# Ring slots of the expert gathers counted from each token tile, and the sums read two picks later

## The chip, the cores and the metric

The kernel runs on one core of one Trainium2 chip. The metric is the device time of one execution in microseconds (us), as the median of several executions. The profile is of one execution; its times are counted from the start of the profiled span.

## What is computed

One layer of a decoder for a prompt of 1024 tokens and 64 sample tokens. The change lies in the last part, the PEER retrieval: each token picks 128 experts (8 heads x 16), and for each the row `u` is multiplied with the token's vector and the row `v` is added, weighted by the result. The rest of the reference (normalised input projection, mLSTM memory, dilated attention, output projection) comes before it.

```python
def block(xblk):
    ...
    gate = jax.nn.softmax(fv, axis=-1)
    act = jax.nn.gelu(jnp.einsum('nd,nhkd->nhk', xblk, u_tab[eidx]), approximate=False)
    return jnp.einsum('nhk,nhkd->nd', (gate * act).astype(xblk.dtype), v_tab[eidx])
```

## The kernel before, in words

The kernel has four stages, one after the other. The first three end near 1030 us; stage 3, the rest of the time, is what the change touches.

**Tiles and picks.** Stage 3 goes over the tokens in tiles of 128 (one token for each partition): `NT` = 8 tiles of the prompt, numbers 0 to 7, with `PICKS` = 128 picks each, and tile 8, which packs the 64 sample tokens on 128 partitions with `HALF` = 64 picks. That is 8 x 128 + 64 = 1088 picks. For each pick c of tile i every engine does its part, in a program written out by Python loops (nothing of it is a loop on the chip):

- GpSimd (POOL) gathers for each partition one row of `experts`, 2048 numbers in f32 (`u` and `v` together), so 1 MB for a pick, into one of the `N_SLOTS` = 6 slots of `ring` (L1325). Ahead of the issue it waits until the pick that used this slot last has been added up (semaphore `summed`), and for pick 0 of a tile also until the tile's indices are there (`idx_next`, or `idx_packed` for tile 8).
- VectorE (DVE) waits for the slot and multiplies and sums the `u` half with `h2_of`: the dot (L1700). It counts up `dots`.
- ScalarE (ACT) makes gelu of the dot (L1525), scales it by the gate (L1526) and spreads it over a diagonal matrix (L1529), which has four buffers. It counts up `diag`.
- TensorE (PE) multiplies the diagonal with the `v` half and accumulates in two banks of `psum` over all the tile's picks (L1435): two matmuls, which the profile shows as four passes. It counts up `summed`, and that releases the slot.

**Between tiles.** PE's pick 0 starts the sums anew in the same two banks, and so waits until ACT has read the tile's sums out: `read_sums`, two copies of L1516, counted up in `acc_read`. Which pick of the next tile ACT does it ahead of is the constant `C_ACC`. DVE finishes the tile's result at picks 5 and 6 of the next tile (`C_Y`), SyncE (SP) stores it after that and then loads the next `x1`.

**Beside the picks.** During the picks of tile i the engines also prepare tile n = i + 1 (`search`: output projection, norm, queries, scores, top 16, indices) and the sample attention (`sample`), at fixed pick numbers. The indices of the next tile are ready at pick 121 (`C_PLACE` + 14, L1617), for tile 8 at pick 122 (`C_EARLY`). When they are, SP loads the rows `mixed` for the tile after (L1240).

**Slots before.** The slot of a pick is its number over all tiles, modulo 6 (`slot_of`). 128 is not a multiple of 6, so a tile starts at another slot each time, and each gather waits for the pick six before it, across the tiles too: pick 0 of a tile waits for pick 122 of the tile before it, pick 1 for 123, pick 5 for 127.

Of the kernel before, what the change touches and what calls it, by code (L numbers as in the profile page):

```python
# [53 lines left out]
PICKS = HEADS * TOPK  # L54
# [140 lines left out]
def layer(nc, ins, outs):  # L195

    with ExitStack() as ctx:
        mem = ctx.enter_context(nc.sbuf_tensor("mem", [P, MEM], F32))
        psum = ctx.enter_context(nc.psum_tensor("psum", [P, 8, 512], F32))
        sig = Signals(nc)  # L200
        scratch = {
            "mod": nc.dram_tensor("mod_rows", [NC9, 6 * D], F32),
            "bias": nc.dram_tensor("bias_rows", [H_B, LTAB], F32),
            "qkv": nc.dram_tensor("qkv_rows", [NTOK, 3 * W_B], F32),
            "mix": nc.dram_tensor("mix_rows", [NTOK, D], F32),
            "x1": nc.dram_tensor("x1_rows", [NTOK, D], F32),
        }
        small = Region(mem, 0, END_SMALL)
        table = small.take(N_CONST)
        const = {k: table[:, a:a + n] for k, (a, n) in PLACE.items()}  # L210
        const["qk_gain"] = small.take(2 * HD)
        const["gate_bias"] = small.take(2 * H_A)
        const["mo_gain"] = small.take(W_A)
        const["att_gain"] = small.take(W_B)
        const["conv"] = small.take(CONV_W + 1, 8)
        with nc.Block() as block:
            stage0(nc, block, sig, mem, psum, const, table, ins, scratch)
        sig.retire(keep=("w_in_in",))
        with nc.Block() as block:
            stage1(nc, block, sig, mem, psum, const, ins, outs, scratch)  # L220
        sig.retire(keep=("cache_out",))
        with nc.Block() as block:
            stage2(nc, block, sig, mem, psum, const, ins, outs, scratch)
        sig.retire()
        with nc.Block() as block:
            stage3(nc, block, sig, mem, psum, const, ins, outs, scratch)
# [907 lines left out]
C_TURN, C_TURNED, C_OUT, C_X1, C_SQ, C_H2, C_TURN2 = 1, 4, 7, 14, 20, 23, 27  # L1134
C_Q, C_QCOPY, C_SCORE, C_BEST = 33, 37, 39, 43
C_PLACE = 107
C_ACC, C_Y, C_EARLY = 0, 5, 122
HALF = PICKS // 2
N_SLOTS = 6

# [6 lines left out]
def stage3(nc, block, sig, mem, psum, const, ins, outs, scratch):  # L1147
# [12 lines left out]
    ring = work.take(N_SLOTS, 2, D)  # L1160
# [20 lines left out]
    diag = work.take(4, P)  # L1181
# [4 lines left out]
    s_blocks = s_probs[:, 0:4 * HD].rearrange("p (b e) -> p b e", b=4)  # L1186
    s_sq = s_probs[:, 4 * HD:5 * HD]
    s_rows = ring[0:NS, 0].rearrange("p a n -> p (a n)")[:, 0:2 * W_B]

    def slot_of(i, c):  # L1190
        return (i * PICKS + c) % N_SLOTS

    def round_of(i, c):
        return (i * PICKS + c) // N_SLOTS

    def step_at(i, c):

# [16 lines left out]
    def each(tile):  # L1214

        tile(None, 0)
        for i in range(NT):
            tile(i, i + 1)
        tile(NT, None)

    def packed(i):
        return i == NT

    def picks_of(i):
        return HALF if packed(i) else PICKS
# [86 lines left out]
    @block.gpsimd  # L1312
    def _(pool):
        def tile(i, n):
            if i is None:
                return
            for c in range(picks_of(i)):
                s = slot_of(i, c)
                before = i * PICKS + c - N_SLOTS
                if i == 0 and c == 0:  # L1320
                    pool.wait_ge(sig["s_rows_ps"], 1)
                if c == 0:
                    pool.wait_ge(sig["idx_packed"] if packed(i) else sig["idx_next"], 1 if packed(i) else i + 1)
                pool.wait_ge(sig["summed"], PICKS + max(before + 1, 0))
                pool.indirect_dma_start(out=ring[:, s].rearrange("p a n -> p (a n)"), out_offset=None, in_=ins["experts"][:, :],  # L1325
                                        in_offset=bass.IndirectOffsetOnAxis(ap=idx_of[:, i % 2, c:c + 1], axis=0)).then_inc(sig[f"slot{s}"], 16)

        each(tile)

    @block.tensor  # L1330
    def _(pe):
# [96 lines left out]
        def tile(i, n):  # L1428
            for c in range(picks_of(i)):
                if i is not None:  # L1430
                    if c == 0:
                        pe.wait_ge(sig["acc_read"], 2 * i)
                    pe.wait_ge(sig["diag"], i * PICKS + c + 1)
                    for half in range(2):
                        mm = nc.tensor.matmul(psum[:, half], diag[:, c % 4], ring[:, slot_of(i, c), 1, half * 512:(half + 1) * 512], start=c == 0, stop=c == picks_of(i) - 1)  # L1435
                    mm.then_inc(sig["summed"], 1)
                if n is not None:
                    search(n, c)
                sample(i, c)
            if i is None:  # L1440
                pe.wait_ge(sig["s_rows_in"], 16)
                for m in range(2):
                    for j in range(4):
                        tr = nc.tensor.transpose(psum[:, 6 + m, j * NS:(j + 1) * NS], s_rows[:, m * W_B + j * P:m * W_B + (j + 1) * P], ident[0:NS, 0:NS])
                tr.then_inc(sig["s_rows_ps"], 1)

        each(tile)

    @block.scalar
# [97 lines left out]
    def _(dve):  # L1547
# [87 lines left out]
        def pack(n, chain):  # L1635

            chain.wait()
            dve.wait_ge(sig["idx_next"], n + 1)
            chain.step(v.tensor_copy(gate_of[NS:, n % 2, 0:HALF], gate_of[NS:, n % 2, HALF:]))
            v.tensor_copy(idx_of[NS:, n % 2, 0:HALF], idx_of[NS:, n % 2, HALF:]).then_inc(sig["idx_packed"], 1)  # L1640

        def finish_y(i, chain, phase):
            r = out_rows(i)
            if phase == 0:
                dve.wait_ge(sig["acc_read"], 2 * i + 2)
                dve.wait_ge(sig["gate2_in"], 16 * (i + 1))
                chain.step(v.tensor_tensor(scaled[0:r], scaled[0:r], mod_a[0:r], ALU.mult))
            else:
                dve.wait_ge(sig["x1_back"], 16 * (i + 1))
                chain.wait()  # L1650
                v.tensor_tensor(scaled[0:r], scaled[0:r], x1[0:r], ALU.add).then_inc(sig["y"], 1)
# [42 lines left out]
        def tile(i, n):  # L1694
            for c in range(picks_of(i)):
                if i is not None:
                    s = slot_of(i, c)
                    dve.wait_ge(sig[f"slot{s}"], 16 * (round_of(i, c) + 1))
                    row = ring[:, s, 0]
                    v.tensor_tensor_reduce(row, row, h2_of[:, i % 2], 1.0, 0.0, ALU.mult, ALU.add, dots[:, c:c + 1]).then_inc(sig["dots"], 1)  # L1700
                if i and c in (C_Y, C_Y + 1):
                    finish_y(i - 1, chain, c - C_Y)
                if n is not None:
                    search(n, c, chain)
                    if c == C_EARLY and packed(n):
                        pack(n, chain)
                sample(i, c)
            if n is None:
                finish_y(i, chain, 0)
                finish_y(i, chain, 1)  # L1710

        v.memset(dots, 0.0).then_inc(sig["summed"], PICKS)
        v.memset(s_qbd, 0.0).then_inc(sig["s_qbd_fill"], 1)
        each(tile)


# [75 lines left out]
```

## Time and profile before

| | |
|---|---|
| median of 3 runs | 4015.59 us (4015.55 to 4018.9) |
| profiled execution, its own time | 4015.55 us |
| its span | 4013.6 us |
| PE, DVE, ACT, POOL busy share of the span | 83%, 60%, 37%, 30% |
| HBM rate over the span | 364 GB/s |

The profiled execution is one of the three runs shown, and 0.04 us from their median. Busy shares are averages over stages with different limits. The profile has a second table with the span in 40 slices of 100 us; slices 14 to 40 are nearly all stage 3.

### The profile page before, as it was taken

What the parts mean: (1) busy time and instruction counts of PE and PEld (TensorE: products, weight loads), DVE (VectorE), ACT (ScalarE), POOL (GpSimd) and SP (SyncE); (2) the same over time, 40 slices, a digit from 0 to 9 for tenths busy, and PEclk for the clock granted to TensorE, in tenths of its full rate; (3) what the DMA queues carried; (4) which work ended last, traced back from release to release, by engine and by line L of the source; (5) the groups of instructions that cost most, each with busy time, mean ns of one, the idle gap of its engine ahead of it and who ended that gap; (6) DMA issues with size and microseconds to landing.
All of it is one profiled execution on the core that took longest, in us unless ns stands there. A gap on an engine that the chain in (4) does not pass through costs nothing.

```text
span 4013.6 us, 38733 instructions
## 1 busy us (share of the span) xinstructions
PE 3345.9 (83%) x12560; PEld 1695.1 (42%) x12560; DVE 2396.1 (60%) x5540; ACT 1492.0 (37%) x4321; POOL 1203.1 (30%) x1157
## 2 busy tenths in 40 slices
PE   4999997675589789888978988897888888779877
PEld 2656664354244235334423433442343344235322
DVE  0355553355567747856774775576477557747854
ACT  0243443471333433433333333333333333433333
POOL 0000001100343334433343343344334343434432
PEclk6799998798799999999999999999999999999999
DMA  7234545803799999999999999999999999999998
GB/s 308 96 142 177 199 142 184 261 25 156 302 418 419 408 415 419 415 415 418 404 415 418 414 419 414 407 419 412 414 406 419 416 416 417 395 356 415 416 408 357
DMA packets 202644, 1392.18 MB, mean 347 GB/s; under 512 B 25526, under 2 KB 26358, under 8 KB 57410
## 3 DMA queue, kind: packets, MB, share of 16 engines
q0 software_dynamic: 164064, 1175.62, 71.8%
q1 hardware_dynamic: 36362, 197.92, 13.5%
q10 hardware_dynamic: 2016, 16.16, 1.0%
q8 instruction: 100, 1.64, 0.2%
q14 instruction: 102, 0.84, 0.1%
HBM read 1362.56 MB, written 98.33 MB: 364 GB/s over the span
## 4 chain that ended last, share of the span: by engine, by line
DMA 39%; PE 22%; DVE 9%; ACT 5%; issue 2%; POOL 0%; SPq 0%; ACTq 0%; POOLq 0%; DVEq 0%
DMA mem<-in_experts,mem 38%; PE psum L1435 17%; DVE mem L1700 5%; PE psum L1355 2%; PE psum L1373 2%; ACT mem L1529 2%; ACT mem L1526 1%; DVE mem L1630 1%; DVE mem L1629 1%; DMA mem<-mod_rows 1%; ACT mem L1525 1%; DVE mem L1633 1%; ACT L1525 0%; PE psum L1423 0%; DVE mem L1589 0%
## 5 line engine op out<-in xcount | busy, mean ns | idle before, releaser
L1435 PE MATMUL psum<-mem 128*128 128x512 f32 x4352 | 2140.4, 621 | 478.4 <-ACT mem L1529 474.1
L1700 DVE CUSTOM_DVE_ANT_0 mem<-mem 128x1024 f32<-128x1024 f32 x1088 | 1330.2, 1223 | 1024.5 <-DMA mem<-in_experts,mem 1013.2
L1325 POOL DMA_INDIRECT mem<-in_experts,mem x1088 | 1163.3, 1069 | 2058.0 <-PE psum L1435 1754.8
L1435 PEld LDWEIGHTS psum<-mem 128*128 128x128 f32 x4352 | 768.3, 193 | 1527.4 <-ACT mem L1529 840.1
L1525 ACT ACTIVATE mem<-mem 128x1 f32<-128x1 f32 x1088 | 220.4, 203 | 1771.1 <-DVE mem L1700 1770.3
L1529 ACT ACTIVATE mem<-mem 128x128 f32<-128x128 f32 x1088 | 436.8, 401 | 35.6
L1373 PEld LDWEIGHTS psum<-mem 128*128 128x128 f32 x2304 | 301.3, 193 | 128.8 <-issue 124.0
L541 PE MATMUL psum<-mem 128*128 128x512 f32 (+3 forms) x864 | 339.0, 543 | 2.1 <-DVE mem L664 1.2
L1526 ACT ACTIVATE mem<-mem 128x1 f32<-128x1 f32 x1088 | 320.2, 294 | 35.4
L1373 PE MATMUL psum<-mem 128*128 128x128 f32 x2304 | 304.6, 277 | 2.4 <-ACT mem L1459 0.7
L541 PEld LDWEIGHTS psum<-mem 128*128 128x128 f32 (+1 forms) x864 | 148.6, 189 | 163.3 <-issue 161.8
L443 POOL DMA_DIRECT2D qkv_rows<-mem x9 | 5.1, 563 | 568.3 <-DVE mem L787 519.7
L1629 DVE MAX8 mem<-mem 128x8 f32<-128x128 f32 (+1 forms) x432 | 146.4, 339 | 12.7
L572 PE MATMUL psum<-mem 128*128 128x128 f32 (+1 forms) x1152 | 149.1, 297 | 0.0
L572 PEld LDWEIGHTS psum<-mem 128*128 128x128 f32 x1152 | 146.2, 211 | 1.0 <-issue 0.2
L1630 DVE FIND_INDEX8 mem<-mem 128x8 uint32<-128x128 f32 (+1 forms) x432 | 143.1, 331 | 0.0
L1355 PE MATMUL psum<-mem 128*128 128x512 f32 x288 | 136.0, 599 | 7.0 <-DMA mem<-in_w_out 7.0
L1101 DVE CUSTOM_DVE_ANT_0 mem<-psum,mem 128x128 f32<-128x128 f32 (+7 forms) x64 | 48.5, 757 | 104.0 <-PE psum L959 80.0
L1700 DVE DVE_READ_ACCUMULATOR2_ANT mem<- 128x1 f32 x1088 | 89.6, 82 | 0.0
L1355 PEld LDWEIGHTS psum<-mem 128*128 128x128 f32 x288 | 55.3, 192 | 76.7 <-issue 76.7
L1383 PEld LDWEIGHTS psum<-mem 128*128 128x128 f32 x288 | 53.4, 190 | 73.1 <-issue 72.6
L258 PE MATMUL psum<-mem 128*32 128x512 f32 x192 | 34.1, 796 | 49.1 <-DMA mem<-in_w_ada 49.0
(262 smaller groups left out, 2113.3 us busy)
## 6 DMA issues: line engine op xcount, KB each, us to landing
out_k_s<-in_cache_k SPq DMA_DIRECT2D x8, 4080.0 KB, 17.9
out_v_s<-in_cache_v SPq DMA_DIRECT2D x8, 4080.0 KB, 29.8
mem<-in_keys_t SPq DMA_DIRECT2D x40, 512.0 KB, 8.5
mem<-in_vals SPq DMA_DIRECT2D x40, 512.0 KB, 8.1
mem<-mod_rows SPq DMA_DIRECT2D x34, 512.0 KB
mem<-in_experts,mem POOLq DMA_INDIRECT x1088, 10.9
mem<-in_w_ada POOLq DMA_DIRECT2D x16, 1024.0 KB, 6.5
mem<-in_w_in ACTq DMA_DIRECT2D x8, 1796.0 KB, 30.5
```

What stands on the lines that cost most here:

```text
L541: mm = nc.tensor.matmul(psum[0:rows, bank, at:at + n], h_t[:, k, 0:rows], w_in[:, k, col:col + n], start=k == 0, stop=k == KD - 1)
L572: mm = nc.tensor.matmul(psum[:, c // 4, c % 4 * P:c % 4 * P + rows], w_in[:, k, O_QK + c * P:O_QK + (c + 1) * P], h_t[:, k, 0:rows], start ...
L1325: pool.indirect_dma_start(out=ring[:, s].rearrange("p a n -> p (a n)"), out_offset=None, in_=ins["experts"][:, :], in_offset=bass.Indirect ...
L1355: mm = nc.tensor.matmul(psum[:, 3 + half], turned[:, k], w_out[:, k, half * 512:(half + 1) * 512], start=k == 0, stop=k == KD - 1)
L1373: mm = nc.tensor.matmul(psum[:, 5, j % 4 * P:j % 4 * P + P], w_q[:, k, j * NKEY:(j + 1) * NKEY], turned[:, k], start=k == 0, stop=k == KD - 1)
L1435: mm = nc.tensor.matmul(psum[:, half], diag[:, c % 4], ring[:, slot_of(i, c), 1, half * 512:(half + 1) * 512], start=c == 0, stop=c == pic ...
L1525: chain.link(a.activation(weight[:, c:c + 1], dots[:, c:c + 1], ACT.Gelu))
L1526: chain.link(a.activation(weight[:, c:c + 1], weight[:, c:c + 1], ACT.Copy, scale=gate_of[:, i % 2, c:c + 1]))
L1529: a.activation(diag[:, c % 4], spread, ACT.Copy, scale=weight[:, c:c + 1]).then_inc(sig["diag"], 1)
L1629: chain.link(v.max(values[:, at:at + 8], src))
L1630: chain.step(v.max_index(places[:, at:at + 8], values[:, at:at + 8], src))
L1700: v.tensor_tensor_reduce(row, row, h2_of[:, i % 2], 1.0, 0.0, ALU.mult, ALU.add, dots[:, c:c + 1]).then_inc(sig["dots"], 1)
```

## The change

The slot of a pick becomes its number within the tile, modulo 6. Every tile starts at slot 0. The round of a slot is counted with `uses`, the number of picks of a whole tile that use it (22 for slots 0 and 1, 21 for slots 2 to 5), and `last_use` is the last pick of a tile in each slot: 126, 127, 122, 123, 124, 125. The first six gathers of a tile wait for these picks of the tile before. From pick 6 on each gather waits for the pick six before it, as it did. `C_ACC` goes from 0 to 2: ACT reads the sums of the tile before ahead of pick 2 and no more ahead of pick 0.

```diff
-C_ACC, C_Y, C_EARLY = 0, 5, 122
+C_ACC, C_Y, C_EARLY = 2, 5, 122
...
-    def slot_of(i, c):
-        return (i * PICKS + c) % N_SLOTS
-
-    def round_of(i, c):
-        return (i * PICKS + c) // N_SLOTS
+    uses = [len(range(s, PICKS, N_SLOTS)) for s in range(N_SLOTS)]
+    last_use = [s + N_SLOTS * (uses[s] - 1) for s in range(N_SLOTS)]
...
-                s = slot_of(i, c)
-                before = i * PICKS + c - N_SLOTS
+                s = c % N_SLOTS
+
+                before = c - N_SLOTS if c >= N_SLOTS else last_use[s] - PICKS
...
-                pool.wait_ge(sig["summed"], PICKS + max(before + 1, 0))
+                pool.wait_ge(sig["summed"], i * PICKS + PICKS + before + 1)
...
-                        mm = nc.tensor.matmul(psum[:, half], diag[:, c % 4], ring[:, slot_of(i, c), 1, half * 512:(half + 1) * 512], start=c == 0, stop=c == picks_of(i) - 1)
+                        mm = nc.tensor.matmul(psum[:, half], diag[:, c % 4], ring[:, c % N_SLOTS, 1, half * 512:(half + 1) * 512], start=c == 0, stop=c == picks_of(i) - 1)
...
-                    s = slot_of(i, c)
-                    dve.wait_ge(sig[f"slot{s}"], 16 * (round_of(i, c) + 1))
+                    s = c % N_SLOTS
+                    dve.wait_ge(sig[f"slot{s}"], 16 * (i * uses[s] + c // N_SLOTS + 1))
```

## Rows read from the trace of the kernel before

**Rows 1.** The page's head, PE's row and the 40 slices of the DMA engines.

```profile
span 4013.6 us, 38733 instructions
...
PE 3345.9 (83%) x12560; PEld 1695.1 (42%) x12560; DVE 2396.1 (60%) x5540; ACT 1492.0 (37%) x4321; POOL 1203.1 (30%) x1157
...
DMA  7234545803799999999999999999999999999998
```

**Rows 2.** Busy time in three stretches; last columns: PE clock, DMA share, GB/s.

```profile
3478.00:3480.00 2.00, 2.00 (x4) 0.86 (x3) 0.76 (x2) 0.90 (x3) 1.56 (x1) 0.59 0.05 18
3838.03:3852.99 14.96, 11.34 (x25) 4.18 (x25) 8.54 (x13) 6.37 (x20) 6.35 (x7) 1.00 1.01 420
1040.00:4000.00 2960.00, 2521.88 (x8156) 1164.61 (x8155) 1915.64 (x4247) 1127.15 (x3611) 1157.59 (x1082) 0.98 1.01 411
```

**Rows 3.** Waits from tile 1 on: total us, times, longest.

```profile
PEld psum L1435 <- ACT mem L1516: 20.4, 7, 2.9
ACT mem L1516 <- PE psum L1435: 17.0, 8, 2.5
```

**Rows 4.** Timeline of POOL, last tile boundary: gathers of picks 0 and 4.

```profile
3828.11 1.99 POOL L1325 DMA_INDIRECT mem<-in_experts,mem  x1 [2.05 <-PE psum L1435]
...
3837.58 0.94 POOL L1325 DMA_INDIRECT mem<-in_experts,mem  x1 [1.55 <-PE psum L1435]
```

**Rows 5.** Timeline of PE, same boundary: picks 126 and 127.

```profile
3835.33 1.98 PE L1435 MATMUL psum<-mem 128*128 128x512 f32 x4 [0.51 <-ACT mem L1529]
3837.83 1.98 PE L1435 MATMUL psum<-mem 128*128 128x512 f32 x4 [0.52 <-ACT mem L1529]
```

**Rows 6.** Timeline of DVE, same boundary: dots of picks 127, 0 and 2.

```profile
3835.54 1.23 DVE L1700 CUSTOM_DVE_ANT_0 mem<-mem 128x1024 f32<-128x1024 f32 x1 [1.27 <-DMA mem<-in_experts,mem]
...
3838.03 1.23 DVE L1700 CUSTOM_DVE_ANT_0 mem<-mem 128x1024 f32<-128x1024 f32 x1 [1.26 <-DMA mem<-in_experts,mem]
...
3843.02 1.23 DVE L1700 CUSTOM_DVE_ANT_0 mem<-mem 128x1024 f32<-128x1024 f32 x1 [1.26 <-DMA mem<-in_experts,mem]
```

**Rows 7.** Timeline of ACT, same boundary: the sums read, pick 2's diagonal.

```profile
3839.85 1.08 ACT L1516 ACTIVATE mem<-psum 128x512 f32<-128x512 f32 x2 [2.07 <-PE psum L1435]
...
3844.85 0.40 ACT L1529 ACTIVATE mem<-mem 128x128 f32<-128x128 f32 x1
```

**Rows 8.** Timeline of SP, first boundary: its issue after the indices.

```profile
1367.84 0.33 SPq L1240 DMA_DIRECT2D mem<-mix_rows  x1
```

**Rows 9.** Timeline of POOL and DVE where the DMA queues ran dry, boundary of tiles 6 and 7.

```profile
3477.92 1.64 POOL L1325 DMA_INDIRECT mem<-in_experts,mem  x1 [5.53 <-PE psum L1435]
...
3481.18 0.95 POOL L1325 DMA_INDIRECT mem<-in_experts,mem  x1 [1.62 <-PE psum L1435]
...
3484.27 1.22 DVE L1700 CUSTOM_DVE_ANT_0 mem<-mem 128x1024 f32<-128x1024 f32 x1 [2.94 <-DMA mem<-in_experts,mem]
...
3487.55 0.94 POOL L1325 DMA_INDIRECT mem<-in_experts,mem  x1 [0.78 <-PE psum L1435]
3489.14 1.22 DVE L1700 CUSTOM_DVE_ANT_0 mem<-mem 128x1024 f32<-128x1024 f32 x1 [3.63 <-DMA mem<-in_experts,mem]
```

**Rows 10.** Timeline of POOL and DVE in tile 0: picks 19 and 20.

```profile
1079.14 0.94 POOL L1325 DMA_INDIRECT mem<-in_experts,mem  x1 [2.17 <-PE psum L1435]
...
1082.58 1.88 POOL L1325 DMA_INDIRECT mem<-in_experts,mem  x1 [2.50 <-PE psum L1435]
...
1084.90 1.23 DVE L1700 CUSTOM_DVE_ANT_0 mem<-mem 128x1024 f32<-128x1024 f32 x1 [0.15 <-DMA mem<-in_experts,mem]
...
1088.92 1.22 DVE L1700 CUSTOM_DVE_ANT_0 mem<-mem 128x1024 f32<-128x1024 f32 x1 [2.18 <-DMA mem<-in_experts,mem]
```

**Rows 11.** Timeline of PE after pauses: in tile 2, and tile 0's start.

```profile
1798.29 9.79 PE L1435 MATMUL psum<-mem 128*128 128x512 f32 x16 [4.45 <-ACT mem L1529]
...
1038.64 5.59 PE L1435 MATMUL psum<-mem 128*128 128x512 f32 x8 [39.27 <-ACT mem L1529]
```

**Rows 12.** Busy time in the stretch after the first of these pauses.

```profile
1796.90:1803.70 6.80, 5.41 (x7) 2.32 (x8) 3.73 (x6) 2.94 (x10) 0.94 (x1) 0.50 1.01 423
```

## The prediction

> **What bounds the kernel now.** I read the page's head and its 40 slices first. Over the whole span PE is busiest (83%), but that is an average over four stages. From slice 14 on, where the gathers run, the DMA engines show 9 tenths in every slice but the last [rows 1]. The table of stretches makes that exact: from 1040 to 4000 us the DMA share is 1.01 at 411 GB/s, while PE is busy 2521.88 of 2960 us [rows 2]. So stage 3 is bound by moving 1088 gathers of 1 MB. In a stretch with nothing but gathers the rate is 420 GB/s [rows 2], and 1.049 MB at that rate is 2.50 us: the spacing of the dots on DVE (from 3835.54 to 3838.03 is 2.49, and the next two picks take 4.99 [rows 6]). I call 2.49 us the beat.
>
> The last boundary, of tiles 7 and 8, is the cleanest, so the working is done there. The reader is to see that the beat doesn't notice the boundary: pick 127 has its dot at 3835.54, pick 0 at 3838.03, and DVE waits for DMA before each [rows 6]. ACT's reading of the sums does cost a wait (ACT 17.0 us for PE over 8 boundaries, PE's weight loads 20.4 us for ACT [rows 3]), but it lies beside the stream of gathers: the ring holds some 10 us of transfers issued ahead (pick 0 issued at 3828.11, dot at 3838.03 [rows 4, 6]).
>
> **The change, part by part.** There are 8 boundaries (tiles 0|1 to 7|8). At tile 0's start all waits are met by the initial count of `summed`, before and after. From pick 6 of a tile on, the gathers wait for what they waited for. The waits of POOL are as many as before, and so are all instructions. What differs is this.
>
> *Step 1, the issue of picks 0 and 1.* Pick 0 used to wait for pick 122; now for 126. Pick 1 waits for 127. Picks 2 to 5 wait for 122 to 125, done long before, but they stand behind pick 1 in POOL's order. POOL does nothing but gathers in this stage, so nothing else is queued behind the wait. PE ends pick 126 at 3835.33 + 1.98 = 3837.31 [rows 5]. The gather that waited for it before, pick 4, was issued at 3837.58, 0.27 later [rows 4, 5]. Pick 0 also carries the wait for the indices, and its idle time before is 2.05 us against 1.55 [rows 4], so I add 0.5: issue at 3838.1. That is 2.55 us after the dot of pick 127, whose transfer was the last one in the queue. So the DMA queue runs dry at every boundary.
>
> *Step 2, from an issue on a dry queue to the dot.* The trace has one place where the queue did run dry: between 3478 and 3480 us the DMA share is 0.05 [rows 2]. The gather issued at 3477.92 has its dot at 3484.27, 6.35 us later; the next, issued at 3481.18 with 512 KB of other loads among it, takes 7.96 [rows 9]. In tile 0 pick 20, issued at 1082.58 when only one gather was ahead of it, took until 1088.92, 6.34 us; pick 19 took 5.76 (1079.14 to 1084.90) [rows 10]. I take 6.35, between ends of 5.76 and 7.96. So pick 0's dot comes at 3838.1 + 6.35 = 3844.45 and not at 3838.03: 6.4 us later (5.8 to 8.0). Pick 1, issued at 3839.81 + 0.27 = 3840.1, could have its dot at 3846.4; the beat behind pick 0 gives 3846.9, so it adds nothing. Picks 2 to 5 are issued behind it at POOL's 0.94 us each [rows 4] and a little between them, so faster than the beat, and follow in the beat, until 3856.9 for pick 5.
>
> For this term the Trainium skill has a formula (DMA: Bandwidth & Descriptors, Anatomy of one DMA — SWDGE): about 2.0 us fixed and bytes / 436e3. That gives 4.4 us for 1 MB, and with it step 2 would cost 4.5 us and the eight boundaries 36. The rows here, at 5.76 to 7.96 us from issue to dot, are longer, and the sum goes by them.
>
> *Step 3, the sums read at pick 2 instead of pick 0.* Pick 1's diagonal is ready 2.23 us after its dot (pick 2 before: dot 3843.02, diagonal from 3844.85 for 0.40 [rows 6, 7]), at 3849.1. Then ACT reads the sums, 1.08 us [rows 7], and PE may start pick 0 at 3850.3. It has been idle since 3839.8, so for 10.5 us. After a pause of 4.45 us the granted clock was 0.50, so 1.2 GHz, for 6.8 us [rows 12], and four picks took 9.79 us where four single ones take 4 x 1.98 = 7.9 [rows 5, 11]; after the long idle before tile 0 two picks took 5.59 instead of 4.0 [rows 11]. So a restart costs 1.6 to 1.9 us or a little more; I take 1.8, all on pick 0. PE then ends pick 0 at 3850.3 + 1.98 + 1.8 = 3854.1, and pick 6 is issued at 3854.4. At that time little is left in the queue. Its dot can come 6.35 later, at 3860.7; in the beat it would be 3844.45 + 6 x 2.49 = 3859.4. That is 1.3 us lost again. Without the clock's fall it would be 3858.9, in time with 0.5 to spare. Pick 7 is issued some 2 us after pick 6 and keeps the beat, if the clock is back by then; if not, another 1 us. ACT reading later, by itself, stands in nobody's way: DVE wants the sums at pick 5.
>
> *Nothing fills the gap.* SP's load of `mixed` goes out once, when the indices are there at pick 121 (1367.84 at the first boundary [rows 8]), so six beats, 15 us, ahead of the dot of pick 127, and the stores and loads of the next tile wait for pick 6. The lost time isn't recovered later either: for the rest of a tile the DMA share is 1.01 already [rows 2], and a gather can't go faster than the beat.
>
> *Sum.* 6.4 + 1.3 = 7.7 us per boundary, times 8 = 61.7. One boundary (6|7) is disturbed already: pick 0's dot was at 3489.14; pick 4, which waits for 126, was issued at 3487.55, so pick 0 would go out at 3488.05 and its dot come at 3494.4, 5.3 us later and not 6.4. That takes off 1.1. The sum is 60.5, on the profiled execution's 4015.55: 4076 us. That execution is the median of the runs within 0.04 us.
>
> **The rivals.**
>
> *A, the forecast:* a dry queue at each boundary, and a second loss behind the slow restart of PE: 4066 to 4094. Low end: 6.4 and little of the second. High end: 6.4 + 1.3 and a further 2 (pick 7 late, or an answer above 6.35), times 8 = 78.
>
> *B, the first loss alone:* PE's restart doesn't reach the ring. With answers of 5.76 to 6.35 us: 8 x 5.8 - 1.1 = 45 to 8 x 6.4 - 1.1 = 50, so 4061 to 4066. It speaks for it that at full clock pick 6 is 0.5 us in time; against it, that PE slowed after every pause like this that I found.
>
> *C, a dry queue answers faster than any row:* the two places of 6.35 were not wholly idle ones. The least that rows allow is POOL's 0.94 and the transfer of 2.49 [rows 4, 6], 3.4 us: 8 x (2.55 + 3.4 - 2.49) = 28, so from 4043 to 4061. By the formula of the Trainium skill quoted above (DMA: Bandwidth & Descriptors, Anatomy of one DMA) it would be 4015.6 + 36 - 1, about 4051; no row of the trace is as short.
>
> *D, worse:* each first answer takes 7.96 us, as the one row of 7.96, and pick 7 is late too: 8 x (8.0 + 1.3 + 1) = 82 and more, 4098 to 4115. But that row had other loads among it.
>
> *E, no change:* the ring catches up within the tile's remaining 300 us. For this the DMA engines would have to be idle somewhere in a tile; at a share of 1.01 they are not [rows 2]. 4008 to 4024.
>
> *F, faster:* the read of the sums stands on the path at each boundary, and moving it behind two picks takes that away: up to the 17.0 to 20.4 us of rows 3, so 3995 to 3999. It decides only if pick 0's gather is in time anyway, so if the queue doesn't run dry. The dots in the beat across the boundary speak against it [rows 6].
>
> **How the numbers follow.** Chances: A 0.62, B 0.17, C 0.08, D 0.06, E 0.04, F 0.03. The likeliest gives 4076. The range of 8 in 10 takes A and most of B: 4060 to 4094. A difference of 0.2% is 8 us and about what a measurement of this kernel tells from none; slower takes A to D, 0.93, within 0.2% is E, 0.04, faster is F, 0.03.
>
> **What would show it.** Step 1: POOL's issue of pick 0 follows PE's end of pick 126, after some 12 us of idle time where it has 2.05 now, and the stretch behind the dot of pick 127 shows a DMA share far under 1. Step 2: the dot of pick 0 comes 8.9 us after that of 127 and picks 1 to 5 in the beat; if it comes 11 us after, D; if 7, C. Step 3: PE pauses 10 us, its clock shows 0.50 at the restart, and pick 6's dot is 3.8 us after pick 5's; if 2.5, B. I am wrong altogether if DVE's wait for DMA at the boundaries doesn't grow, or if it grows and shrinks by as much later in the tile, above all where the search runs.

## The result, and the profile after

The changed kernel takes 4086.6 us (median of 4, 4084.18 to 4087.81) against 4017.24 us for the kernel before on the same chip (median of 4, 4015.55 to 4020.08). The ratio is 1.0171, with a 95% interval of 1.0153 to 1.0188: slower by 1.7%, 69 us. The forecast was 4076 us and a range of 4060 to 4094. The profiled execution of the changed kernel took 4085.36 us.

The page's head, PE's row and the 40 slices of the DMA engines, as in [rows 1]:

```profile
span 4083.3 us, 38733 instructions
...
PE 3370.9 (83%) x12560; PEld 1709.7 (42%) x12560; DVE 2396.1 (59%) x5540; ACT 1493.6 (37%) x4321; POOL 1213.5 (30%) x1157
...
DMA  7244545722999999999999999999999999999998
```

The instructions are as many as before and DVE's busy time is the same, 2396.1 us. So the 69.7 us that the span has grown are waits. The 40 slices can't show them: a slice is 102 us, and a dry time of 4.5 us leaves it at 9 tenths. The table of stretches can (columns as in [rows 2]): the first is ahead of pick 0's data at the last boundary, the second while it arrives, the third PE's restart, the fourth all of stage 3:

```profile
3897.00:3901.50 4.50, 3.92 (x8) 1.35 (x8) 1.23 (x2) 0.92 (x4) 0.94 (x1) 1.00 0.05 9
3901.50:3905.40 3.90, 0.05 (x1) 0.00 (x0) 0.07 (x1) 0.00 (x0) 2.81 (x3) 0.82 0.98 349
3912.30:3915.60 3.30, 3.30 (x4) 1.34 (x5) 1.53 (x4) 1.33 (x5) 0.00 (x0) 0.50 1.01 425
...
1040.00:4070.00 3030.00, 2541.68 (x8158) 1175.36 (x8159) 1917.16 (x4251) 1129.33 (x3614) 1167.97 (x1082) 0.96 0.99 402
```

For 4.5 us the DMA share is 0.05 at 9 GB/s; over the stage, from 1040 us on, it went from 1.01 to 0.99 and from 411 to 402 GB/s. Now the same boundary on the timelines, POOL (picks 0, 1, 2 and 6), PE (126, 127, and the restart), DVE (127, 0, 1, 2, 5, 6) and ACT (the sums), as [rows 4 to 7]:

```profile
3899.84 0.94 POOL L1322 DMA_INDIRECT mem<-in_experts,mem  x1 [12.03 <-PE psum L1432]
3901.82 0.94 POOL L1322 DMA_INDIRECT mem<-in_experts,mem  x1 [1.05 <-PE psum L1432]
3903.06 0.94 POOL L1322 DMA_INDIRECT mem<-in_experts,mem  x1 [0.30 <-issue]
...
3916.18 0.94 POOL L1322 DMA_INDIRECT mem<-in_experts,mem  x1 [7.57 <-PE psum L1432]
```

```profile
3897.08 1.98 PE L1432 MATMUL psum<-mem 128*128 128x512 f32 x4 [0.51 <-ACT mem L1526]
3899.56 1.98 PE L1432 MATMUL psum<-mem 128*128 128x512 f32 x4 [0.50 <-ACT mem L1526]
3912.13 14.04 PE L1432 MATMUL psum<-mem 128*128 128x512 f32 x25 [10.58 <-ACT mem L1513]
```

```profile
3897.28 1.23 DVE L1697 CUSTOM_DVE_ANT_0 mem<-mem 128x1024 f32<-128x1024 f32 x1 [1.25 <-DMA mem<-in_experts,mem]
3905.33 1.23 DVE L1697 CUSTOM_DVE_ANT_0 mem<-mem 128x1024 f32<-128x1024 f32 x1 [6.82 <-DMA mem<-in_experts,mem]
3908.87 1.22 DVE L1697 CUSTOM_DVE_ANT_0 mem<-mem 128x1024 f32<-128x1024 f32 x1 [2.31 <-DMA mem<-in_experts,mem]
3911.37 1.22 DVE L1697 CUSTOM_DVE_ANT_0 mem<-mem 128x1024 f32<-128x1024 f32 x1 [1.26 <-DMA mem<-in_experts,mem]
...
3918.84 1.26 DVE L1697 CUSTOM_DVE_ANT_0 mem<-mem 128x1024 f32<-128x1024 f32 x1 [1.24 <-DMA mem<-in_experts,mem]
...
3923.18 1.23 DVE L1697 CUSTOM_DVE_ANT_0 mem<-mem 128x1024 f32<-128x1024 f32 x1 [1.94 <-DMA mem<-in_experts,mem]
```

```profile
3911.01 1.06 ACT L1513 ACTIVATE mem<-psum 128x512 f32<-128x512 f32 x2
```

The reader is to see four things. POOL stands 12.03 us before pick 0, where it stood 2.05 [rows 4]. The dot of pick 0 comes 8.05 us after that of 127, where it came 2.49 after [rows 6]. The dot of pick 1 comes 3.54 us after that, more than a beat. And pick 6, issued after PE's pause of 10.58 us, comes 4.34 us after pick 5.

From the starts of the dots one can add this up over the 8 boundaries: the spacing of two dots less the beat of 2.49 us. The first column is the time of the very first dot, so what the stages before did; it went from 1033 to 1042 us over all the profiles of this study, about as much as runs of one kernel differ by. The last two columns are large in the kernel before too: SP's loads and stores share the DMA engines there (74.72 MB between 1150 and 4013 us; at 420 GB/s that is an estimated 178 us).

| excess over the beat, us, sum of 8 boundaries | first dot at | pick 0 | pick 1 | picks 2-5 | pick 6 | picks 7-12 | rest of stage |
|---|---|---|---|---|---|---|---|
| before | 1036.3 | 2.4 | 0.1 | 1.2 | 0.0 | 45.5 | 210.1 |
| changed | 1038.9 | 44.3 | 8.5 | 0.9 | 15.7 | 46.7 | 210.5 |
| difference | 2.6 | 41.9 | 8.4 | -0.3 | 15.7 | 1.2 | 0.4 |

The differences add up to 69.9 us, within rounding the growth of the span. Nothing is given back in the rest of the tiles (0.4 us).

### The profile page after: what moved, and what is told of

Same layout as the page of the kernel before. It is cut to its first block, busy times and chain, and to the rows that moved or that the text cites. A ratio compares the mean times of both kernels' runs of the same rounds, so it can differ in the third digit from the quotient of the medians.

```text
span 4083.3 us, 38733 instructions
## 1 busy us (share of the span) xinstructions
PE 3370.9 (83%) x12560; PEld 1709.7 (42%) x12560; DVE 2396.1 (59%) x5540; ACT 1493.6 (37%) x4321; POOL 1213.5 (30%) x1157
## 3 DMA queue, kind: packets, MB, share of 16 engines
q8 instruction: 100, 1.64, 0.2%
## 4 chain that ended last, share of the span: by engine, by line
DMA 39%; PE 22%; DVE 9%; ACT 6%; issue 2%; POOL 0%; SPq 0%; ACTq 0%; DVEq 0%; POOLq 0%
DMA mem<-in_experts,mem 38%; PE psum L1432 18%; DVE mem L1697 5%; PE psum L1370 2%; ACT mem L1526 2%; PE psum L1352 1%; ACT mem L1523 1%; DVE mem L1627 1%; DVE mem L1626 1%; DMA mem<-mod_rows 1%; ACT mem L1522 1%; DVE mem L1630 1%; ACT L1522 1%; PE psum L1420 0%; ACT L1461 0%
## 5 line engine op out<-in xcount | busy, mean ns | idle before, releaser
L1432 PEld LDWEIGHTS psum<-mem 128*128 128x128 f32 x4352 | 777.4, 195 | 1585.1 <-ACT mem L1526 810.7
L1370 PEld LDWEIGHTS psum<-mem 128*128 128x128 f32 x2304 | 305.4, 195 | 128.4 <-issue 123.6
L572 PEld LDWEIGHTS psum<-mem 128*128 128x128 f32 x1152 | 146.2, 211 | 1.0 <-issue 0.2
L1352 PEld LDWEIGHTS psum<-mem 128*128 128x128 f32 x288 | 55.3, 192 | 76.5 <-issue 76.5
L1380 PEld LDWEIGHTS psum<-mem 128*128 128x128 f32 x288 | 53.9, 192 | 70.4 <-issue 67.8
```

The costliest lines, as they stand in the source:

```text
L572: mm = nc.tensor.matmul(psum[:, c // 4, c % 4 * P:c % 4 * P + rows], w_in[:, k, O_QK + c * P:O_QK + (c + 1) * P], h_t[:, k, 0:rows], start ...
L1352: mm = nc.tensor.matmul(psum[:, 3 + half], turned[:, k], w_out[:, k, half * 512:(half + 1) * 512], start=k == 0, stop=k == KD - 1)
L1370: mm = nc.tensor.matmul(psum[:, 5, j % 4 * P:j % 4 * P + P], w_q[:, k, j * NKEY:(j + 1) * NKEY], turned[:, k], start=k == 0, stop=k == KD - 1)
```

## The experiments

Ten kernels were run, in three groups; each group shares its runs of the kernel before (medians 4019.07, 4018.53 and 4016.77 us).

**The two halves of the change, apart.** First the changed kernel with the sums read where they were:

```diff
-C_ACC, C_Y, C_EARLY = 2, 5, 122
+C_ACC, C_Y, C_EARLY = 0, 5, 122
```

> The changed kernel with the sums read ahead of pick 0 again; slots and waits as changed. Theory: the changed kernel's 69 us are a dry DMA queue at each boundary (8 x 6.7, of which pick 0 has 5.6 and pick 1 has 1.1) and a second loss at pick 6 (8 x 2), which comes from PE starting pick 0 only after pick 1's diagonal. With the read at pick 0, PE starts some 5 us earlier and pick 6's gather is in time: 4017 + 54 = 4071 us, and pick 6's dot 2.5 us after pick 5's where the changed kernel has 3.4 to 5.0. Rival: the second loss comes from the slots or from the drained ring itself, whoever reads the sums: 4087 us, no change.

Measured: 4067.71 us, ratio 1.0118 (1.0103 to 1.0134). So 49 us of the 69 stay and some 20 go (18.9 by the two medians, 20.7 by what each lies above its own runs of the kernel before). Pick 6's excess is 0.4 us over the 8 boundaries, and those of picks 0 and 1 stay (46.6 and 8.8). PE, POOL (pick 6) and DVE (picks 5 and 6) at the last boundary:

```profile
3895.38 4.81 PE L1432 MATMUL psum<-mem 128*128 128x512 f32 x6 [6.24 <-ACT mem L1526]
```

```profile
3899.40 1.87 POOL L1322 DMA_INDIRECT mem<-in_experts,mem  x1 [3.12 <-PE psum L1432]
```

```profile
3906.72 1.23 DVE L1697 CUSTOM_DVE_ANT_0 mem<-mem 128x1024 f32<-128x1024 f32 x1 [1.26 <-DMA mem<-in_experts,mem]
3909.22 1.23 DVE L1697 CUSTOM_DVE_ANT_0 mem<-mem 128x1024 f32<-128x1024 f32 x1
```

Pick 6 is now issued 7.3 us ahead of pick 5's dot, in the changed kernel 2.7 us ahead, and the beat holds. PE pauses here too (6.24 us) and restarts slowly (six passes in 4.81 us, where picks 126 and 127 took 1.98 for four), but early enough.

Then the kernel before with only the later read (`C_ACC` 0 to 2):

> The kernel before with only the later read of the sums (ahead of pick 2); slots and waits of before. Theory: the ring is full, pick 6's gather goes out 2 us later or, if PE's clock falls in the pause of about 4 us, 4 us later than before; its dot can then come 0 to 1.4 us behind the beat. So 4017 to 4028 us. Rival: the read at pick 0 stood on the path, and moving it gives time back: 4000 us.

Measured: 4037.28 us, ratio 1.0040 (1.0027 to 1.0054), so 18 us and outside of what I expected. The later read costs about the same, 18 to 20 us, with a full ring and with a drained one. In the full ring little of it shows at pick 6 (3.6 us) and most at picks 7 to 12: 67.5 us where the kernel before has 45.5. (The profiled execution took 4044.3 us, 7 more than the median, so its excesses are large.) PE at one boundary, and the stretch of its restart:

```profile
2812.86 6.28 PE L1435 MATMUL psum<-mem 128*128 128x512 f32 x8 [3.97 <-ACT mem L1516]
```

```profile
2812.90:2816.60 3.70, 3.70 (x5) 1.63 (x6) 1.68 (x4) 1.56 (x6) 0.00 (x0) 0.50 0.90 372
```

A pause of 3.97 us is followed by a clock of 0.50, and two picks take 6.28 us. What follows is late for several picks.

**How long POOL waits: a dose.** The kernel before, with pick 0's gather waiting for a later pick (2 more: 124, 3 more: 125, 4 more: 126):

```diff
+                late = {0: 2}.get(c, 0) if i else 0
-                pool.wait_ge(sig["summed"], PICKS + max(before + 1, 0))
+                pool.wait_ge(sig["summed"], PICKS + max(before + 1 + late, 0))
```

> The kernel before; pick 0's gather waits for pick 124 of the tile before and not for 122. Everything else as before. Theory of the dry queue: pick 0 is issued 2.4 us ahead of the dot of pick 127; with an answer of 5.5 us from issue to dot it comes 0.6 us behind the beat, so 5 us in all, with 6.35 us it is 12: 4018 to 4029 us. If every late beat of the issue cost a beat (rival: the ring's depth is all in use), it would be 8 x 5 = 40 us, 4057.

> The kernel before; pick 0's gather waits for pick 125. With 124 it cost 8 us, with 126 it cost 44. From the traces of these runs: issue 2.55 us before, and 2.55 us after the dot of pick 127, answer 5.4 to 5.8 us. So for 125 the issue is 0.05 us after that dot, pick 0's dot 5.6 us after it instead of 2.5: 8 x 3.1 = 25 us, and 0 to 1 us more for each pick 1: 4044 to 4052 us. Rival, the loss is not set by the answer of a dry queue: anything else, as 4027 or 4062.

> The kernel before; pick 0's gather waits for pick 126 of the tile before, as in the changed kernel, but slots rotate as before, pick 1 doesn't wait for 127, and the sums are read ahead of pick 0. Theory of the dry queue: pick 0's dot comes 8.1 us after that of pick 127 and not 2.5, so 8 x 5.6 = 45 us and up to 1.1 more for each pick 1: 4061 to 4071 us. Together with the run that waits for 124 the loss is not in proportion to the beats waited (2 beats nearly nothing, 4 beats all of it). Rival: the slots that restart at each tile are what costs; then this run is at 4017 us.

| pick 0 waits for | issue, us after the dot of 127 | answer (issue to dot) | measured | ratio |
|---|---|---|---|---|
| 122 (before) | -8.7 to -9.2 | 11.2 to 11.7 | 4019.07, 4016.77 | |
| 124 | -2.6 | 5.5 to 6.0 | 4027.26 | 1.0022 (1.0012 to 1.0032) |
| 125 | 0.1 | 6.6 to 6.9 | 4053.83 | 1.0084 (1.0071 to 1.0098) |
| 126 | 2.6 | 5.5 to 5.7 | 4062.80 | 1.0108 (1.0093 to 1.0124) |

(Issue and answer at boundaries 1 to 6.) Two beats later cost 8 us, four beats 44 us: not in proportion. With an answer of 5.5 us pick 0 must be issued 3.0 us ahead of the dot of 127 to stay in the beat, and it was issued 8.7 ahead: the first two and a bit are what the ring holds ahead of need. The run with 125 missed its expectation of 4044 to 4052 us, though two of its five runs lie inside: I had reckoned with an answer of 5.6 us and it was 6.6. DVE at the first boundary, picks 127 and 0, and POOL, pick 0:

```profile
1388.98 1.22 DVE L1701 CUSTOM_DVE_ANT_0 mem<-mem 128x1024 f32<-128x1024 f32 x1 [1.25 <-DMA mem<-in_experts,mem]
1395.64 1.23 DVE L1701 CUSTOM_DVE_ANT_0 mem<-mem 128x1024 f32<-128x1024 f32 x1 [5.43 <-DMA mem<-in_experts,mem]
```

```profile
1389.06 1.95 POOL L1326 DMA_INDIRECT mem<-in_experts,mem  x1 [10.82 <-PE psum L1436]
```

POOL's instruction takes 1.95 us here where it mostly takes 0.94, and starts when DVE's dot does. Its data start later by as much. Nothing moves for 2.7 us from this issue on, where in the changed kernel the transfers begin 1.6 us after it (issue at 3899.84; the first row is of the changed kernel, the other two are of this run):

```profile
3899.80:3901.40 1.60, 1.60 (x4) 0.44 (x3) 0.00 (x0) 0.00 (x0) 0.94 (x1) 1.00 0.00 0
```

```profile
1388.98:1391.70 2.72, 2.22 (x5) 0.77 (x5) 1.23 (x2) 0.90 (x3) 2.33 (x2) 1.00 0.00 0
1391.70:1395.60 3.90, 1.54 (x4) 0.38 (x2) 0.00 (x0) 1.09 (x2) 2.98 (x4) 1.00 0.99 336
```

So the extra 1.0 us of this answer is POOL's, and of the 37 us that this run lost an estimated 7 belong to it (seven boundaries, 1.0 us each). The two go together over the whole trace of the kernel before: where no other DVE work lay beside it, a gather instruction that began 0.2 to 0.4 us after the start of a dot took 1.64 to 1.83 us (36 of them), one that began 0.6 to 0.8 us after it 1.24 to 1.42 (22), one that began 1.2 to 1.4 us after it 0.93 to 0.94 (22). No run took the dot away, so that the dot is the cause is read from this timing and not tested. The run with 126 gives 43.7 us with the slots of before; the 4.9 us between it and the first experiment, which adds pick 1's wait for 127, are less than the spread of the runs. Pick 1's own excess is there without that wait too (6.3 us over the 8).

**Waits or slots.** All waits of the changed kernel, and the later read, on the rotating slots of before (`late = {0: 4, 1: 4}`, `C_ACC` 2):

> The kernel before with its rotating slots, but the waits of the changed kernel: pick 0's gather waits for pick 126, pick 1's for 127, and the sums are read ahead of pick 2. Theory: where the data lies costs nothing, only the waits do: 4087 us, as the changed kernel. Rival: the numbering of the slots matters by itself: clearly off 4087.

Measured: 4090.28 us, ratio 1.0178 (1.0162 to 1.0193), where the changed kernel has 1.0171. No cost of where the data lie can be told from the noise; the waits and the later read account for the whole price.

**PE's clock.** The changed kernel with small matmuls in PE's pause:

```diff
                     if c == 0:
+                        for _ in range(FILL if i else 0):
+                            nc.tensor.matmul(psum[:, 6, 384:512], ident[:, 0:P], ident[:, 0:P], start=True, stop=True)
                         pe.wait_ge(sig["acc_read"], 2 * i)
```

> The changed kernel with 56 small matmuls (identity by identity, into a piece of a bank that nobody reads) on PE ahead of its wait for pick 0 at each boundary; they do no work of the reference. They fill most of PE's pause of 10.7 us. Theory: the second loss (pick 6's dot 3.4 to 5.0 us after pick 5's) is PE's restart at half clock. With the clock at 1.00, pick 0 takes 1.98 us and not 3.78, pick 6's gather goes out 1.8 us earlier, and 8 x 1.3 to 1.8 = 10 to 14 us come back: 4073 to 4077 us. Rival: it is the late read of the sums alone and the clock has no part: 4087 us.

> The changed kernel with 42 instead of 56 of the small matmuls on PE in its pause (they do no work of the reference). In the run with 56 the clock stayed at full speed and pick 0 took 1.88 us instead of 3.78, but the matmuls themselves took 12.3 us, so PE began pick 0 1.6 us later than in the changed kernel and nothing was won (4086.5 us). 42 take 9.2 us and are done before the sums are read. Theory: pick 6's gather goes out 1.9 us earlier than in the changed kernel and 8 x 1.3 to 1.9 = 10 to 15 us come back: 4071 to 4077 us. Rival: the clock has no part in the time: 4087 us again.

With `FILL` = 56: 4086.50 us, ratio 1.0172 (1.0159 to 1.0186), no change where I had expected 4073 to 4077, and inconclusive by itself: pick 0 took 1.9 us and not 3.8, but PE began it 16.6 us after the dot of 127 and not 14.9. With 42: 4080.50 us, ratio 1.0159 (1.0145 to 1.0173). That is 6 us less than the changed kernel in the medians, half of what I expected, and the intervals overlap. In the profile (of the fastest run, 4073.72 us) pick 6's excess fell from 15.7 to 5.8 us, and all up to pick 12 by 6.7. Keeping the clock sent pick 6's gather out 4.5 us ahead of pick 5's dot at most boundaries, not 2.7, but POOL's instruction fell beside a dot there and took 1.5 us and not 0.94. So this run doesn't give the clock's share alone; some 13 of the 19 us of the later read stay in it. PE at the last boundary with 42:

```profile
3890.07 9.54 PE L1431 MATMUL psum<-mem 128*128 128x128 f32 x84
3901.29 4.13 PE L1435 MATMUL psum<-mem 128*128 128x512 f32 x9 [1.68 <-ACT mem L1516]
```

The clear case is the full ring: the kernel before with the later read, and 15 of these matmuls.

> The kernel before with the sums read ahead of pick 2 and 15 of the small matmuls (3.3 us, no work of the reference) in PE's pause of 4.0 us at each boundary. Without them this kernel lost 18 us, more than I had expected (0 to 11). Theory: the loss is PE's restart at half clock (pick 0 in 3.8, pick 1 in 2.7 us), which makes the gathers of picks 6 to 9 late in a ring that is otherwise full; with the clock kept the loss falls to 0 to 6 us: 4017 to 4024. Rival: the 2 us later start of PE is enough by itself: 4030 to 4037.

Measured: 4022.42 us, ratio 1.0012 (1.0003 to 1.0022), where the same kernel without them has 1.0040. Of its 18 us, about 12 go with PE's clock. The excess of picks 7 to 12 is 47.5 us again. What is left lies at one boundary: over picks 0 to 12 seven boundaries have 38.7 us, the kernel before 38.3, and the boundary of tiles 6 and 7 has 15.4 against 10.7. There the small matmuls ended too early, and PE still paused:

```profile
3495.32 5.53 PE L1438 MATMUL psum<-mem 128*128 128x512 f32 x8 [5.36 <-ACT mem L1519]
```

So with a full ring the later start of PE is nearly free as long as the clock is kept. PE at the boundary shown for the run without them, of tiles 4 and 5:

```profile
2786.29 3.51 PE L1434 MATMUL psum<-mem 128*128 128x128 f32 x30
2790.43 3.70 PE L1438 MATMUL psum<-mem 128*128 128x512 f32 x8 [0.63 <-ACT mem L1519]
```

```profile
2790.40:2793.00 2.60, 2.57 (x6) 1.25 (x7) 1.34 (x3) 0.90 (x3) 0.31 (x1) 1.00 1.01 419
```

PE still begins pick 0 4.0 us after the end of pick 127, but the clock is 1.00 and two picks take 3.70 us and not 6.28.

**The read in between.** The changed kernel with `C_ACC` = 1:

> The changed kernel with the sums read ahead of pick 1. PE may start pick 0 about 1 us after pick 0's diagonal, so 1 us later than with the read at pick 0 (4068 us) and 3.5 us earlier than with the read at pick 2 (4087 us). Theory: what the later read costs is the start of PE in relation to the gather of pick 6, and with a start 3.5 us earlier that gather is in time in the drained ring: 4067 to 4072 us. Rival: the cost grows evenly with the pick at which the sums are read: 4077 us.

Measured: 4067.76 us, ratio 1.0131 (1.0113 to 1.0150), as with the read at pick 0 within the noise. One pick later costs nothing that can be told, two cost 19 us. PE then starts some 11.3 us after the dot of 127 and not 14.9, and pick 6's gather goes out 5.8 to 7.2 us ahead of pick 5's dot. No kernel of this study beat the one before.

## Why the prediction was right, and where it missed

*What bounds it, and that nothing fills the gap:* right. Outside the boundaries the dots come as far apart as before: the rest of the stage differs by 0.4 us. Rival E (given back later) falls by that, F (faster) by all runs. The run with the later read alone is slower where F had it faster.

*Step 1, the issue:* right, 2.56 us after the dot of 127 (3899.84 less 3897.28), forecast 2.55; the DMA share of 0.05 is the dry queue. The runs on the old slots (wait for 126, and all waits) show that the wait is the cause.

*Step 2, the answer of a dry queue:* the step missed in two sizes that nearly cancel. The answer was 5.44 to 5.74 us at all eight boundaries, not 6.35. The rows themselves show why: in those of 6.35 and 6.34 POOL's instruction took 1.64 and 1.88 us, in that of 5.76 it took 0.94 [rows 9, 10], and 0.94 is what it took at the boundaries. Less what the instruction took beyond 0.94 us, their answers are 5.65 and 5.40. So pick 0 cost 41.9 us over the 8 and not 51, and its dot came 8.05 us after that of 127, about midway between the signs given for A (8.9) and for C (7). And "it adds nothing" was wrong for pick 1: its answer is 7.1 to 7.4 us at most boundaries, its dot 3.4 to 3.7 us after pick 0's, and that is 8.4 us in all.

The queue isn't idle in between: at the last boundary the DMA share is 0.98 while pick 0's data arrive and 0.97 from 3905.4 to 3908.8 us, pick 1's dot. The single packets of the trace show what is late. Each gather ends with sixteen packets of 4 bytes, as many as there are DMA engines. At the last boundary pick 0's come within 0.5 us (3904.44 to 3904.96), pick 1's over 1.65 us: fourteen by 3907.62, the last two at 3908.28 and 3908.54. Where they lay closest, 0.8 us apart at the boundary of tiles 6 and 7, pick 1's dot was the least late (3.08 us after pick 0's). So pick 1 waits for the last few of its sixteen parts; pick 0, issued on an idle queue, has them all within a short time. Together 50.3 us against 51.2 (8 x 6.4) forecast before the deduction for the disturbed boundary.

The formula of the Trainium skill (DMA: Bandwidth & Descriptors, Anatomy of one DMA — SWDGE), 4.4 us for 1 MB, gives an estimate of 36 us for the eight. The trace doesn't agree: 5.44 to 5.74 us from issue to dot and 41.9 for the eight, and the measurement decides.

*Step 3, the later read and PE's restart:* the mechanism was right as to the order of events, and its size too small. PE started pick 0 at 3912.13, 14.85 us after the dot of 127 (14.8 forecast), after 10.58 us of pause (10.5), with the clock at 0.50; pick 0 took 3.78 us (3.8). But pick 6's excess was 15.7 us and not 10.4. Its answer was 6.0 to 8.2 us and not 6.35 everywhere. That single value for every answer was the weak point. The answers go with how far the sixteen closing packets lie apart: 0.9 us at the shortest answer, 2.4 to 3.0 at those of 7.45 us and more. Less that spread, pick 0's and pick 6's answers are 4.9 to 5.3 us at all boundaries. What spreads them behind other gathers was not tested. The prediction also held that without the clock's fall pick 6 would be in time and the later read in nobody's way. In the full ring that is nearly so (4022.42 us); in the drained one it is not shown, as 4080.50 us with the clock kept is 13 above the read at pick 0. By the experiments the later read as a whole costs 18 to 20 us.

The Trainium skill describes the fall of the clock (TensorE: Matmul & The Clock Gate, HAM oscillation): a PE that pauses for data between bursts drops to half rate and pays for the restart each time. The traces agree: the granted clock was 0.50 after pauses of 3.97 and of 10.58 us, and 1.00 where the pause was filled.

*The deduction for the boundary of tiles 6 and 7:* too small. I took off 1.1 us; up to pick 12 that boundary lost 4.1 us against 8.0 to 11.1 at the others. In the kernel before, too, its queue was short: pick 0's gather went out 3.1 us ahead of the dot of 127 and not 8.7.

The sum: 51.2 + 10.4 - 1.1 = 60.5 forecast; 41.9 + 8.4 + 15.7 + 1.3 for all else in the stage = 67.3 measured, and 2.6 us came from the stages before. Of the cases, A is what happened: 4086.6 us lies in its 4066 to 4094, and the time is above B's 4061 to 4066. That step 2 came out 0.9 us from its forecast is luck, as two misses of 9.3 and 8.4 us cancelled.

## What to carry to other kernels

In a stage bound by DMA, look at how long ahead of its use each transfer is issued (here 11.2 us), and at what a dry queue takes to answer (5.5 us): a wait is free up to the difference and costs roughly what it is longer, at each place where it occurs. For pick 126 that gives 8 x (11.3 - 5.7) = 45 us where 44 were measured, for pick 125 it gives 25 us where 37 were measured, in part because the gather's issue fell on a dot. A ring whose length doesn't divide the number of uses should go on rotating over the loop's edge, or the first gather waits for the last but one use. And a small reordering on an engine with room to spare can still cost: 2 us of later start made PE pause 4 us, the restart was at half clock, and 18 us went in eight places, some 12 of them for the clock.

## What the runs showed of the hardware that was not expected

- The first gather of 1 MB on a dry queue had its dot 5.44 to 5.74 us after the issue; the second, issued 1.98 us later, mostly 7.1 to 7.4 us after its own. Restarting a dry queue so costs some 1.1 us more than its first answer shows: the sixteen closing packets of the first gather lay 0.4 to 0.7 us apart, those of the second 1.4 to 1.9 (0.8 at one boundary).
- With the issue at the very moment of the last dot the answer was 6.6 to 6.9 us in six boundaries, longer than 2.6 us before (5.5 to 6.0) or 2.6 us after (5.5 to 5.7). POOL's gather instruction took 1.95 us beside the dot and 0.94 in the other two, and the data started that much later.
- Matmuls that do no work, put into a pause of 4.0 us on PE, took the ratio of one kernel from 1.0040 (1.0027 to 1.0054) to 1.0012 (1.0003 to 1.0022).
